# The first expert pair's rows: gathered and turned in one set of products

**Trace summary.** How to read it: one execution, slowest core, us unless ns; L and a number is a source line. 1 busy time by engine, 2 the same in 40 slices (tenths; PEclk the granted TensorE clock), 3 DMA queues, 4 the chain that set the end, 5 groups by cost and what they waited for, 6 DMA issues and landing times.

```text
span 1011.4 us, 12083 instructions
## 1 busy us (share of the span) xinstructions
PE 928.0 (92%) x4170; PEld 457.5 (45%) x4170; DVE 459.7 (45%) x1044; ACT 226.3 (22%) x465; POOL 103.2 (10%) x159
## 2 busy tenths in 40 slices
PE   2799999999999999999997999989789999999992
PEld 0355444645534444434442466534643443444441
DVE  1166724324435435435454274725434444543547
ACT  2223223212212121112113214412111211211212
POOL 2300011110010000000002201020001000000002
PEclk9899999899999999999998999999689999999996
DMA  9992252774899999999999474721509999999961
GB/s 302 362 372 90 75 178 94 284 263 141 343 418 419 421 419 420 421 420 419 420 378 368 118 264 177 292 89 41 188 26 419 418 421 420 420 422 419 420 283 63
DMA packets 76361, 301.50 MB, mean 298 GB/s; under 512 B 9546, under 2 KB 9882, under 8 KB 50985
## 3 DMA queue, kind: packets, MB, share of 16 engines
q1 hardware_dynamic: 67224, 280.76, 70.3%
q0 software_dynamic: 7824, 15.60, 4.7%
q10 hardware_dynamic: 1280, 4.72, 1.2%
HBM read 307.67 MB, written 5.31 MB: 309 GB/s over the span
## 4 chain that ended last, share of the span: by engine, by line
PE 77%; DMA 13%; DVE 5%; ACT 2%; SPq 1%; issue 1%; POOLq 0%; DVEq 0%; POOL 0%; ACTq 0%
PE psum L1075 18%; PE psum L733 17%; DMA ring<-in_w_exp_up 9%; PE psum L1102 8%; PE psum L941 4%; PE psum L815 4%; PE psum L1060 3%; PE psum L753 3%; PE psum L1061 3%; PE psum L1037 3%; DMA ring<-in_w_mod 2%; DMA arena<-h_rows,arena 2%; PE psum L989 1%; PE psum L1017 1%; PE psum L839 1%
## 5 line engine op out<-in xcount | busy, mean ns | idle before, releaser
L1075 PE MATMUL psum<-ring,arena 128*64 128x512 f32 x1024 | 227.3, 596 | 5.4 <-DMA ring<-in_w_exp_up 3.4
L733 PE MATMUL psum<-ring,ht 128*128 128x512 f32 (+1 forms) x432 | 170.4, 552 | 5.9 <-DVE ht L1584 3.6
L1075 PEld LDWEIGHTS psum<-ring,arena 128*64 128x64 f32 x1024 | 73.8, 138 | 153.9 <-issue 153.8
L733 PEld LDWEIGHTS psum<-ring,ht 128*128 128x128 f32 x432 | 81.5, 191 | 87.9 <-issue 79.6
L1102 PE MATMUL psum<-ring,arena 128*64 128x512 f32 x512 | 116.9, 599 | 1.0 <-DVE arena L1934 1.0
L1887 DVE TENSOR_TENSOR ht<-ht,psum 128x512 f32<-128x512 f32 x172 | 105.5, 682 | 6.3 <-PE psum L1061 5.2
L1930 DVE TENSOR_TENSOR arena<-arena,psum 128x256 f32<-128x256 f32 x32 | 13.5, 421 | 167.7 <-ACT arena L1441 167.7
L1448 ACT ACTIVATE y_top<-psum,arena 128x512 fp32r<-128x512 f32 x64 | 44.0, 687 | 174.1 <-PE psum L1102 174.1
L1060 PE MATMUL psum<-y_top,to_token 128*128 128x512 f32 x192 | 79.3, 413 | 3.7 <-DVE y_low L1918 3.7
L1918 DVE SCALAR_TENSOR_TENSOR y_low<-psum,arena,y_top 128x512 fp32r<-128x512 f32 x64 | 48.0, 751 | 69.6 <-ACT y_top L1448 69.6
L1061 PE MATMUL psum<-y_low,to_token 128*128 128x512 f32 x192 | 76.4, 398 | 0.0
(11 more groups left out here) (312 smaller groups left out, 892.6 us busy)
## 6 DMA issues: line engine op xcount, KB each, us to landing
ring<-in_w_exp_gate SPq DMA_DIRECT2D x32, 2048.0 KB, 16.6
ring<-in_w_exp_up SPq DMA_DIRECT2D x32, 2048.0 KB, 20.6
ring<-in_w_exp_down SPq DMA_DIRECT2D x32, 2048.0 KB, 18.7
ring<-in_w_mod SPq DMA_DIRECT2D x24, 2048.0 KB, 17.3
ring<-in_w_in_even SPq DMA_DIRECT2D x5, 2048.0 KB, 19.9
ring<-in_w_in_odd SPq DMA_DIRECT2D x3, 2048.0 KB, 20.1
ring<-in_w_out_even SPq DMA_DIRECT2D x2, 2048.0 KB, 8.4
shift_scale<-mod_rows POOLq DMA_DIRECT2D x2, 2048.0 KB, 9.7
```

The costliest lines, as they stand in the source:

```text
L733: mm = pe.matmul(psum[:, to, 0:cols], HT[:, b, k, :], w[:, k, :], start=(k == 0), stop=(k == KC - 1))
L1075: mm = pe.matmul(psum[64 * e:64 * e + 64, 2, :], XT[:, k, 64 * e:64 * e + 64], RG[:, gate:gate + 2, e, k, :], start=(k == 0), stop=(k == K ...
```

**Timings so far.**

| what | value |
|---|---|
| median of three runs | 1008.06 us |
| profiled execution | 1013.23 us |
| its span | 1011.4 us |
| TensorE busy (PE) | 928.0 us, 92% |
| VectorE busy (DVE) | 459.7 us, 45% |
| ScalarE busy (ACT) | 226.3 us, 22% |
| mean transfer rate | 298 GB/s |
| mean granted TensorE clock | 0.963 |

**Reference program.**

```python
def hier_moe(h, ...):                      # h: 384 tokens x 1024
    ...                                    # router: top group, two experts in it
    combine = jnp.sum(jax.nn.one_hot(expert, N_EXPERTS) * gate[..., None], axis=1)
    hid = jax.nn.silu(jnp.einsum('nd,edf->nef', x, w_g)) * jnp.einsum('nd,edf->nef', x, w_u)
    hid = hid * combine[:, :, None]
    y = hid.reshape(B * T, N_EXPERTS * D_EXPERT) @ w_d.reshape(N_EXPERTS * D_EXPERT, D)
```

**Modification.** The rows of the first pair are no longer made, copied and turned. For each of the eight strides of `h`'s channels, three products (one for each block of tokens) with the strided `h` as the weights and `first_hot` as the moving operand give the turned rows in the same PSUM places where the transposes had put them. `XT` is copied from there as before. The two copies to `XS[0]`, the semaphore `first_rows_in` and the first call of `turn_rows` are gone.

```diff
-                def first_rows(n):
-
-                    for b in range(NB):
-                        mm = pe.matmul(bank(n), first_hot[:, b, :], H[:, b, n * 512:(n + 1) * 512], start=(b == 0), stop=(b == NB - 1))
-                    mm.then_inc(S("routing_ps"), 1)
+                def first_columns(half):
+
+                    for kk in range(4):
+                        for b in range(NB):
+                            mm = pe.matmul(psum[:, half, kk * P:(kk + 1) * P], H[:, b, 4 * half + kk:D:KC], first_hot[:, b, :], start=(b == 0), stop=(b == NB - 1))
+                    mm.then_inc(M("x_ps"), 1)
...
-                first_rows(0)
-                first_rows(1)
+                first_columns(0)
+                first_columns(1)
...
-                    if first and q == 0:
-                        pe.wait_ge(S("first_rows_in"), 2 * (l + 1))
-                    else:
-                        pe.wait_ge(M(f"gathered_{v}"), 16 if first else q * 8 + 8 * v)
+                    pe.wait_ge(M(f"gathered_{v}"), 16 if first else q * 8 + 8 * v)
...
-                turn_rows(0, 0, first=True)
...
-                act.wait_ge(S("routing_ps"), 6 * l + 3)
-                act.copy(XS[0][:, 0:512], bank(0)).then_inc(S("first_rows_in"), 1)
                 x_copies(0, first=True)
...
-                dve.wait_ge(S("rows_cleared"), 3 * (l + 1))
-                dve.wait_ge(S("routing_ps"), 6 * l + 4)
-                dve.tensor_copy(XS[0][:, 512:D], bank(1)).then_inc(S("first_rows_in"), 1)
-                dve.wait_ge(S("routing_ps"), 6 * l + 5)
+                dve.wait_ge(S("routing_ps"), 4 * l + 3)
```

More of the change, by code:

```diff
@@ L1786, in wide @@
                     return v.rearrange("p (b o) -> p b o", o=1).broadcast_to([P, NB, n])
-                dve.wait_ge(S("routing_ps"), 6 * l + 1)
+                dve.wait_ge(S("routing_ps"), 4 * l + 1)
                 link(dve.tensor_copy(LG.rearrange("p b n -> p (b n)"), psum[:, 7, 0:NB * 36]))
@@ L1821, in experts @@
                 link(dve.scalar_tensor_tensor(odd.rearrange("p (j b) -> p b j", j=2), ef.rearrange("p (j b) -> p b j", j=2), -2.0, top_f, ALU.mult, ALU.add))
-                dve.wait_ge(S("routing_ps"), 6 * l + 2)
+                dve.wait_ge(S("routing_ps"), 4 * l + 2)
                 count = psum[:, 6, 0:NB * 32].rearrange("p (b n) -> p b n", b=NB)
@@ L1936, in table @@
                 def table():
-                    dve.wait_ge(S("routing_ps"), 6 * l + 6)
+                    dve.wait_ge(S("routing_ps"), 4 * l + 4)
                     found = psum[:, 7, 0:PLACES]
```

**Estimate beforehand.** Layer 1's weight queue stands still, its six slots full, so the first gate and up product's start sets the end. Net 3.2 - 1.4 - 0.4 = 1.4 us, plus perhaps tenths from layer 0: 1006.4 us, range 1004.8 to 1008.5.

**After the run.** The edit cost 0.62% of the run time.

The kernel became slower: 1017.0 us, the median of five runs (1013.54 to 1020.32), against 1008.3 us for five runs before (1007.64 to 1012.17). The ratio is 1.0062, with a 95% interval of 1.0033 to 1.0092, so the change costs 3.3 to 9.3 us; the two medians lie 0.86% apart, which the interval holds. The forecast was 1006.4 us, and 1008.5 at most.

A forecast was written before the change was run, and what follows sets the result against it.

The forecast's parts named there:

- layer 0 was counted as nought: Layer 0's loop start: transfers run at 430 GB/s whatever TensorE does, so savings there count as nought, perhaps a few tenths.
- the price of a record: New products, layer 1: 0.12 to 0.14 us a record at full clock, 0.24 at half; 48 records take 8.5 us.
- The half clock: Layer 1's 48 records: clock rises about 5.5 us in, 23 records before it at 0.24 us, 25 behind it.
- The way that was named to a slower kernel: Clock stays half throughout 48 records: 11.5 us instead of 8.5, kernel 1010.5 us; slower by over 0.2% had chance 0.08.
- What was removed: Layer 1, behind the records: turns and the wait for their copies go, 3.2 us shrink to the small product's 1.4.

**Why the prediction failed.**

The forecast was a gain of about 1.4 us, nearly all of it from layer 1, as layer 0 was counted as nought; a loss of over 0.2% was given a chance of 0.08. The kernel lost 0.62% (0.33 to 0.92).

**The main cause: the new products read `h` in steps of eight f32, and that doubles their time.** The 24 new products of a layer, 48 short records in the trace, took 11.75 us with the step and 5.60 us with the same records on neighbouring channels (layer 0, both at full clock). With that one edit the kernel stood at 0.9986 (0.9964 to 1.0008) of the time of the kernel before, instead of 1.0062 (1.0033 to 1.0092), each against runs of the kernel before beside it. With a step of two the records took 5.89 us; with a step of four 0.23 us each, at half clock and at full; with the strided operand on the moving side 11.41 us.

The Trainium skill's page "Advanced Engine Details and Errata" (section SBUF Cachelines) says that at least two hits on a 16-byte line are needed to absorb the latency of the memory. The products agree, with 0.12 us a record for two f32 in a line and 0.23 to 0.24 for one. The Trainium skill's page "SBUF — State Buffer" (section "Door 1: The DMA port swizzle (why `[64,N]` ≈ `[32,N]`)") counts four f32 as a free stride. Here a step of four was not free (0.23 us a record), and the measurement decides. The line is a reading that fits the products, not a cause shown: eight transposes with one f32 in a line took 1.12 us, eight of contiguous data 1.09, and why they are spared stays open.

**The step that failed first: the price of a record.** It was taken from those eight transposes, 1.12 us for eight, 0.12 to 0.14 us each. They do read in steps of eight, but each shows as one record, while a product of two f32 operands shows as two, and the step costs it what it does not cost them. The f32 products with a short moving operand in the same stretch (0.11 us with two moving columns) have contiguous weights and said nothing of the step. So 48 records were put at 8.5 us in layer 1 and took 11.6.

**The half clock was a wrong worry.** The estimate was 0.24 us a record at half clock and 0.12 at full, near the 0.21 and 0.11 us from start to start of records on neighbouring channels. The strided records took 0.24 us at both: 15 in 3.64 us at half, 48 in 11.50 at full. The clock did rise under them, 3.8 us after the first record, and bought nothing. The way that was named to a slower kernel (clock low throughout, 1010.5 us) got the length of 48 records right, 11.5 us, for a reason that was not so; that was luck.

**What was removed was sized well.** Behind the new products comes a small product, and then the first pair's gate and up product (the gate product), with which the layer's expert loop starts. From the start of the small product to the gate product layer 1 needed 3.2 us before, with the transposes and the copies in between, and 748.38 - 747.05 = 1.3 us after; 1.4 were forecast. That saves 1.9 us, and 48 records that take 11.6 us where the old twelve took 8.1 cost 3.5: a loss of 1.6 us in layer 1. With layer 1 changed alone the kernel stood at 1.0010 (0.9989 to 1.0031), which allows that loss and does not prove it.

**Counting layer 0 as nought failed too.** The weight transfers ran at 430 GB/s there, and it was concluded that a shift of TensorE is absorbed. That holds only while the queue has something to move. The weights pass through six slots, and the first of them comes free when the first gate product ends. That end moved from 17.3 us after the first record to 22.8. Everything issued had landed by then, and the rate fell to 94 and 98 GB/s in two stretches of two microseconds; before the change it stayed between 397 and 442 GB/s from 278 to 296 us. Layer 1 began 2.0 us later, counted from the first record of layer 0, and 3.6 us later, counted from the issue of the first up weights, which in the trace after came 1.6 us further ahead of TensorE. The second count is the fairer one: with neighbouring channels, no dry spell and a head start of 7.0 us it gives 471.3 us, before the change 470.6. With layer 0 changed alone the queue stood at 6 and 0 GB/s for four microseconds, layer 1 began 3.6 us later by the first count and 6.6 by the second, and the kernel stood at 1.0028 (1.0012 to 1.0045). Most of the loss shown is layer 0's.

**What stays open.** By the first count the two traces of before and after account for 3.7 us (0.36%), by the second for 5.3 us (0.52%); the two kernels with one layer changed add to 0.38%. All lie inside 0.33 to 0.92%. The head start of the weights differs between traces (3.8 us in the trace before, 5.4 in the trace after, 6.8 with layer 0 changed alone), ahead of anything the change touches, and the dry spell was longest where the weights came first; one trace per kernel doesn't tell how often each case occurs. Part of the difference between traces is the clock in the gate product behind the new records: 7.09 us at full clock, 8.5 to 9.65 where it fell for 3.4 us or more. That happened before the change as well (8.58 us in layer 0), and its share stays open too.

**What to carry to other kernels.**

Price a product from a row of its own kind: same type, same step of both operands, product and not transpose. Steps of eight f32 made a 128-column record twice as long here, on either side of the product (0.24 us against 0.12), and steps of four did nearly as much to the weights (0.23). So a turn fused into a product has to keep the step to one or two elements, for instance by laying out the gate and up weights for contiguous channels. Such a layout was not measured, and whether it gains anything is open: with contiguous channels the kernel stood at 0.9964 to 1.0008 of its time before. Transfers at full rate absorb a delay only up to the moment when the queue runs dry: before calling a stretch absorbed, find when the last issued transfer lands, and compare it with when the next slot comes free. When two traces are compared, check that the transfers had the same head start.

**What the runs showed of the hardware.**

- An f32 product of 128 columns took 0.12 us a record at full clock with neighbouring or every second element (5.60 and 5.89 us for 48), 0.23 us with every fourth, 0.24 with every eighth. The strided ones take as long at half granted clock as at full (every eighth: 15 in 3.64 us and 48 in 11.50); neighbouring ones do not (0.21 us from start to start at half, 0.11 at full).
- The cost is the same for the strided operand as weights (11.75 us for 48) and as moving data (11.41 us), while eight transposes of data with the same step of eight took 1.12 us, and eight of contiguous data 1.09 us.
- Weight transfers that ran at 397 to 442 GB/s fell to 94 and 98 GB/s, in two stretches of two microseconds, when the first slot came free 23.2 us after the first record of the layer in place of 17.7. With layer 0 changed alone the weights had been issued earlier and the slot came free after 24.8 us; they fell to 6 and 0 GB/s.
